# Twelve modulation slabs of the second layer: from among the state-space heads to four places around and behind them

## The chip, the cores and the metric

The kernel runs as one program on 1 core of one Trainium2 chip. The metric is the device time of one execution in microseconds (us), as the median of several runs. TensorE (PE) does the matmuls, VectorE (DVE), ScalarE (ACT) and GpSimd (POOL) the rest, and SyncE (SP) issues most transfers.

## The reference, cut to what matters

Two blocks run one after the other on a sequence of 256 tokens of width 1024. The second block has two layers, and each of them is steered by a conditioning vector `c`:

```
sc_lat = silu(c)
# layer i, from ada_w[i] (1024 x 6144): six vectors of 1024
sh1, s1, g1, sh2, s2, g2 = split(sc_lat @ ada_w[i] + ada_b[i], 6)
xn = modulate(rmsnorm(h, norm_mix_g[i]), sh1, s1)   # h * (1 + scale) + shift
y  = ssd_mixer(xn, ...)             # layer 0: state-space heads
y  = conformer_conv_module(xn, ...) # layer 1: pw1, gate, 31-tap conv, norm, pw2
h  = h + g1 * y
h  = h + g2 * swiglu(modulate(rmsnorm(h, norm_ffn_g[i]), sh2, s2), w_in, w_out)
```

The first half of layer 1's product (`sh1, s1, g1`) is needed at the norm ahead of `pw1`; the second half (`sh2, s2, g2`), which this change moves, only at the norm ahead of the last SwiGLU.

## The kernel before

**Tiles and slabs.** Every weight reaches the chip as a slab of 128 x 2048 float32 (1 MB). SP brings the slabs in the order of the list `STAGES` into a ring of four slots (`ring`, L2571); slab g is issued when TensorE has begun slab g-3. For most weights ScalarE then makes a rounded copy (`hi`, L3091; `hi_swo`, L1141), GpSimd subtracts it from the original in two halves (`lo`, L2469; `lo_swo`, L471), and TensorE multiplies three products per tile: high by high, high by low, low by high. TensorE waits for both halves of GpSimd's subtraction of a slab.

**Modulation slabs.** The 24 slabs of layer 1's `ada_w` are multiplied in plain float32 with `sc_in` as the stationary operand of 32 columns (`ada_into`, L2147), each slab at its own place of the columns, so that all of a group add up in one PSUM bank. ScalarE copies the bank out, TensorE turns it to columns (`columns_of`, L2155) and VectorE adds the bias (`mod_group`). The first twelve are done earlier. The last twelve come one or two to a group of heads: `HEAD_ADA = [2, 1, 2, 1, 2, 1, 2, 1]`, in bank 7.

**State-space heads.** After the convolution of the state-space layer (`read_out(0..3)`, `state(0..7)`) come 32 heads q in 8 groups g of 4. For each head TensorE sums decays (`sums`, L1588), VectorE takes a minimum (`bounded`, L885), ScalarE takes exponentials (`decays`, L1252 and L1258), VectorE multiplies (`head`, L897 and L900), and TensorE multiplies two heads at a time (`two_heads`, L1650). The other slots of TensorE in a group hold two modulation parts, two parts of the gate projection `sz` (`gate_part`, L1601), `tokens_of` (L1623) and `scores_of` (L1631). Once per group VectorE runs `inputs_of` (L859), `combine` (L909, L918) and `split_y` (L926), and ScalarE `turned` (L1223) and `gate_of` (L1242); GpSimd adds squares (`add_squares`, L501). At the end of the heads ScalarE and GpSimd start on the output projection `swo`: `hi_swo(0)` stands at head 28, `hi_swo(1)` at head 30, `hi_swo(2)` and `(3)` behind head 31.

**Behind the heads.** `swo` (8 slabs, L1690), RMS norm, SwiGLU `h0` (22 slabs) and `ho0` (11), RMS norm, `pw1` (8), the depthwise convolution, `pw2` (4), RMS norm, `h1`, `ho1`, the final norm. A norm is `rms_to_T` on TensorE (gate broadcasts L1392, turns L1408), `residual` on VectorE and `rms_to_T` on ScalarE (`row_squares` L1294, `tile_out` L1303), with GpSimd's power in between (L2447). In the convolution VectorE does five channel groups tap by tap (L993), TensorE two through diagonal matrices (`conv_of`, L1765), and `column_sums` (L1746) add up for the norm.

Every engine runs its own list in the order written. Counting semaphores tie them together; nothing reorders.

## Time and profile before

| | us |
|---|---|
| median of 3 runs | 1968.67 (1966.87 to 1974.68) |
| the profiled execution, its own time | 1967.69 |
| span of its trace | 1966.0 |
| TensorE busy | 1867.6 (95%) |
| GpSimd busy | 1295.6 (66%) |
| VectorE busy | 1103.4 (56%) |
| ScalarE busy | 1004.8 (51%) |

The trace starts and ends inside the execution, so its span is 1.69 us shorter than the execution's own time. A busy share is a mean over stages with different limits: what a change in one stage is worth has to be read from that stage.

### The profile page before, as it was taken

To read this page: it belongs to the slowest core of one execution; us is meant where nothing else is said; L and a number is where in the kernel's file an instruction comes from. 1 tells how busy PE (TensorE), PEld (TensorE's weight loads), DVE (VectorE), ACT (ScalarE), POOL (GpSimd) and SP (SyncE) were. 2 spreads that over 40 slices of the span, in tenths; PEclk is the share of its full clock that TensorE was granted. 3 is DMA by queue.
4 is the path that set the end of the run, shared out by engine and by line. 5 is a ranking of instruction groups with operands and counts; after the bars stand their busy time and mean duration, and the time that the engine had idled before them with its cause. 6 is when DMAs were issued, how large, how long until landed. Compare 5 with 4: busy or idle time off the path is not lost.

```text
span 1966.0 us, 34046 instructions
## 1 busy us (share of the span) xinstructions
PE 1867.6 (95%) x13649; PEld 1681.5 (86%) x13649; DVE 1103.4 (56%) x1540; ACT 1004.8 (51%) x1698; POOL 1295.6 (66%) x601
## 2 busy tenths in 40 slices
PE   7989999999999989989999999999999999989997
PEld 7979798887999967979988888877679987979986
DVE  5383236642540065245556755788828983957991
ACT  4664445543444456435663544378745545555542
POOL 8758567787888805837889434300479996728995
PEclk9999999999999999999999999999999999989999
DMA  7435378874555544625554222244445554325552
GB/s 271 151 118 205 108 266 311 310 291 169 193 193 187 196 154 151 257 86 193 192 201 169 87 86 86 86 174 149 151 160 192 192 188 150 135 89 181 192 192 107
DMA packets 49219, 342.33 MB, mean 174 GB/s; under 512 B 5264, under 2 KB 7312, under 8 KB 8144
## 3 DMA queue, kind: packets, MB, share of 16 engines
q1 hardware_dynamic: 47440, 331.02, 46.5%
q0 software_dynamic: 1664, 9.70, 1.3%
q8 instruction: 82, 1.34, 0.3%
q14 instruction: 33, 0.27, 0.0%
HBM read 339.65 MB, written 1.05 MB: 173 GB/s over the span
## 4 chain that ended last, share of the span: by engine, by line
PE 74%; DVE 11%; ACT 5%; POOL 5%; issue 4%; DMA 1%; DVEq 0%; POOLq 0%; SPq 0%; ACTq 0%
PE bank L1953 16%; PE bank L1885 11%; PE bank L1888 11%; PE bank L1891 11%; POOL w_lo L2469 4%; PE bank L1926 2%; PE bank L1929 2%; PE bank L1441 2%; PE bank L1931 2%; PE bank L1438 2%; PE bank L1440 2%; PE bank L1690 2%; ACT arena L1258 1%; PE bank L2139 1%; DVE arena L788 1%
## 5 line engine op out<-in xcount | busy, mean ns | idle before, releaser
L2469 POOL TENSOR_TENSOR w_lo<-ring,w_hi 128x1024 fp32r<-128x1024 f32 x416 | 1014.7, 2466 | 183.6 <-ACT w_hi L3091 165.9
L1885 PE MATMUL bank<-x_hi,w_hi 128*128 128x256 f32 x2176 | 612.2, 281 | 16.9 <-POOL w_lo L2469 13.0
L1891 PE MATMUL bank<-x_lo,w_hi 128*128 128x256 f32 x2176 | 608.2, 280 | 0.0
L3091 ACT ACTIVATE w_hi<-ring 128x1024 fp32r<-128x1024 f32 x460 | 460.8, 1051 | 270.8 <-DMA ring<-slabs_dram 264.0
L1888 PE MATMUL bank<-x_hi,w_lo 128*128 128x256 f32 x1824 | 510.6, 280 | 0.0
L1885 PEld LDWEIGHTS bank<-x_hi,w_hi 128*128 128x128 f32 x2176 | 416.0, 191 | 27.7 <-issue 27.7
L1891 PEld LDWEIGHTS bank<-x_lo,w_hi 128*128 128x128 f32 x2176 | 414.4, 190 | 0.0
L1888 PEld LDWEIGHTS bank<-x_hi,w_lo 128*128 128x128 f32 x1824 | 348.9, 191 | 0.0
L3013 ACT ACTIVATE arena<-bank 128x512 f32<-128x512 f32 (+1 forms) x179 | 98.1, 562 | 262.6 <-PE bank L1891 184.1
L462 POOL TENSOR_TENSOR w_lo<-ring,w_half 128x1024 fp32r<-128x1024 f32 x32 | 78.1, 2447 | 95.1 <-ACT w_half L1132 95.1
L2469 POOL TENSOR_TENSOR w_hi<-ring,w_hi 128x1024 fp32r<-128x1024 f32 x44 | 104.4, 2396 | 45.5 <-ACT w_hi L3091 45.5
L1953 PE MATMUL bank<-w_hi,h_hi 128*128 128x512 f32 x352 | 111.2, 394 | 4.5 <-POOL w_lo L2469 2.7
L788 DVE SCALAR_TENSOR_TENSOR arena<-bank,pt,arena 128x508 f32<-128x508 f32 (+3 forms) x128 | 87.2, 682 | 46.3 <-ACT arena L1147 42.4
L1953 PE MATMUL bank<-w_lo,h_hi 128*128 128x512 f32 x352 | 110.8, 392 | 0.0
L1953 PE MATMUL bank<-w_hi,h_lo 128*128 128x512 f32 x352 | 110.4, 391 | 0.0
L2684 DVE TENSOR_TENSOR arena<-arena 128x256 f32<-128x256 f32 x44 | 95.0, 2158 | 25.3 <-ACT arena L3163 13.9
L1438 PE MATMUL bank<-s_hi,w_half 128*128 128x512 f32 (+1 forms) x288 | 101.8, 353 | 2.4 <-DVE s_lo L704 2.4
L2972 DVE CUSTOM_DVE_ANT_0 arena<-bank,dist 128x512 f32<-128x512 f32 x32 | 22.1, 692 | 142.9 <-PE bank L2359 142.3
L1441 PE MATMUL bank<-s_hi,w_lo 128*128 128x512 f32 (+1 forms) x288 | 99.8, 346 | 0.0
L1440 PE MATMUL bank<-s_lo,w_half 128*128 128x512 f32 (+1 forms) x288 | 99.1, 344 | 0.0
L1888 PE MATMUL bank<-x_hi,w_hi 128*128 128x256 f32 x352 | 98.1, 279 | 0.0
L501 POOL TENSOR_TENSOR dist<-dist,xt 128x512 f32<-128x512 f32 x8 | 10.3, 1286 | 129.4 <-ACT xt L1223 129.4
(378 smaller groups left out, 3698.6 us busy)
## 6 DMA issues: line engine op xcount, KB each, us to landing
ring<-slabs_dram SPq DMA_DIRECT2D x308, 1024.0 KB, 4.8
lnrow<-ln_dram POOLq DMA_DIRECT2D x6, 1024.0 KB, 7.0
arena<-slabs_dram SPq DMA_DIRECT2D x4, 1024.0 KB, 8.6
xt<-xT_dram SPq DMA_DIRECT2D x1, 1024.0 KB, 5.7
xt<-memT_dram SPq DMA_DIRECT2D x1, 1024.0 KB, 11.9
x<-x_dram SPq DMA_DIRECT2D x1, 1024.0 KB, 13.6
arena<-ctx_dram POOLq DMA_DIRECT2D x1, 1024.0 KB, 7.0
lnrow<-ln_dram POOLq DMA_DIRECT2D x2, 512.0 KB, 4.7
```

The lines of the kernel that those rows point to most:

```text
L788: ins = v.scalar_tensor_tensor(out=d3[:, :, lo:hi], in0=s3[:, :, lo + o:hi + o], scalar=pt[:, scw + k * 32 + j:scw + k * 32 + j + 1], in1= ...
L1438: ins = pe.matmul(dst, wh[:, k, :], hi_(k), start=(k == 0), stop=False)
L1440: pe.matmul(dst, wh[:, k, :], lo_(k), start=False, stop=False)
L1441: ins = pe.matmul(dst, wl[:, k, :], hi_(k), start=False, stop=(k == KC - 1))
L1885: ins = pe.matmul(dst, wh[:, k, c], src[0][:, k, :], start=(k == 0 and (ch == 0 or not both)), stop=False, skip_group_check=both)
L1888: ins = pe.matmul(dst, wl[:, k, c], src[0][:, k, :], start=False, stop=False, skip_group_check=both)
L1891: ins = pe.matmul(dst, wh[:, k, c], src[1][:, k, :], start=False, stop=(k == KC - 1), skip_group_check=both)
L1953: ins = pe.matmul(bank[2 * tt + h][:, :], st, w[:, k, h * 512:(h + 1) * 512], start=(first and n == 0), stop=(end and n == 2))
L2469: pool.tensor_tensor(dst[:, c], ring[:, s, c], rounded.bitcast(F32), ALU.subtract).then_inc(S["lo_ready"], 1)
L2684: step(v.tensor_tensor(act[:, u, :], act[:, u, :], val, ALU.mult))
L3013: a.activation(dst, bank[b][:, :] if src is None else src, ACT.Copy if not kw else ACT.Identity, **kw).then_inc(free["act"][b], 1)
L3091: a.activation(w_hi[:, g % RING, c], ring[:, g % RING, c], ACT.Copy) \
```

## The change

The twelve slabs are split. Three are multiplied ahead of the heads, behind the last `state`; one at head 31. The other eight no longer pass through the ring: in four pairs (`TAIL_ADA`) SP brings them to buffers that are free at that time, issued behind the ring's slabs `swo`+5, `ho0`+4, `pw1`+3 and `pw1`+5. TensorE multiplies each pair in one piece (`modulation_aside`): pair 0 first thing in the norm ahead of `h0`, pair 1 first thing in the norm ahead of `pw1`, pair 2 ahead of `conv_of(0)`, pair 3 between the convolution's norm rows and `pw2`. ScalarE copies each out (`tail_kept`), TensorE turns it later (`columns_late`: in `ho0`, in `pw1`, two in `pw2`), and VectorE adds the bias (`mod_group`). Bank 7 is taken early for this, so that states 3 and 7 use bank 1 (`STATE_BANK`). `hi_swo(1)` and the copy of bank 7 move from head 30 to behind head 31.

```diff
-HEAD_ADA = [2, 1, 2, 1, 2, 1, 2, 1]
+HEAD_ADA = [3, 1]
+STATE_BANK = (4, 5, 6, 1)
+TAIL_ADA = [2, 2, 2, 2]
...
-        for _g, _k in enumerate(HEAD_ADA):
-            STAGES.append((f"sa{_g}", [ada_slab(1, _next + u) for u in range(_k)]))
-            STAGES.append((f"sz{_g}", [AT["sz"] + _g]))
-            _next += _k
+        STAGES.append(("sa0", [ada_slab(1, 12 + u) for u in range(HEAD_ADA[0])]))
+        STAGES += [(f"sz{_g}", [AT["sz"] + _g]) for _g in range(8)]
+        STAGES.append(("sa1", [ada_slab(1, 12 + HEAD_ADA[0] + u) for u in range(HEAD_ADA[1])]))
...
+        tail_aside = [[xT, xlat[:, :, :]], [xT, xlat[:, :, :]], [sideT, cut(12288, KC, T)],
+                      [xT, xlat[:, :, :]]]
+        tail_kept = [dist[:, i // 2, (i % 2) * T:(i % 2 + 1) * T] for i in range(4)]
... VectorE
-            mod_group(v, L, 7, 12, 12)
+            mod_group(v, L, 7, 12, sum(HEAD_ADA))
...
             network("h0")
+            mod_group(v, L, 7, TAIL_FROM[0], TAIL_ADA[0])
...
             gated_half(5)
+            mod_group(v, L, 7, TAIL_FROM[1], TAIL_ADA[1])
...
             remainder(KC - 1)
+            mod_group(v, L, 5, TAIL_FROM[2], TAIL_ADA[2])
+            mod_group(v, L, 4, TAIL_FROM[3], TAIL_ADA[3])
... ScalarE
-                if q == SH - 2:
-                    copy_out(7, head_kept, bank[7][:, 0:T])
-                    hi_swo(1)
...
                 if q == SH:
+                    hi_swo(1)
+                    copy_out(7, head_kept, bank[7][:, 0:T])
                     a.wait_ge(S["h0_used"], 1)
                     hi_swo(2)
                     hi_swo(3)
...
                 tile_out(layer, part, 0, 0)
+                if n < 2:
+                    copy_out(7, tail_kept[n], bank[7][:, 0:T])
                 row_squares(n, 3)
...
             diagonals(7, 0, 2 * ROWS - 1)
+            copy_out(2, tail_kept[2], bank[2][:, 0:T])
...
+            copy_out(4, tail_kept[3], bank[4][:, 0:T])
             hi("pw2", 3)
... TensorE
             for g in range(4, SG):
                 state(g)
+            pe.wait_ge(free_of(7), frees(7))
+            modulation_part(0)
             pe.wait_ge(S["conv_done"], L.took("conv_done"))
...
+            def modulation_aside(n, b):
+
+                pe.wait_ge(free_of(b), frees(b))
+                for e in range(TAIL_ADA[n]):
+                    pe.wait_ge(tail_landed[n % 2][e], 16 * (n // 2 + 1))
+                    for k in range(KC):
+                        q = 32 * (k % 4)
+                        ins = pe.matmul(bank[b][q:q + 32, 0:256], sc_at(k, e), tail_aside[n][e][:, k, :],
+                                        start=(e == 0 and k < 4), stop=(e == TAIL_ADA[n] - 1 and k >= 4))
+                fill(ins, b, "act")
...
-                if j < 2:
-                    modulation_part(g, j)
-                else:
+                if j >= 2:
                     gate_part(g, j - 2)
+                if q == SH - 1:
+                    modulation_part(1)
...
-            rms_to_T(xn[0], "h0", 0, 5)
+            def columns_late(n, b):
+
+                pe.wait_ge(free_of(b), frees(b))
+                fill(columns_of(tail_kept[n], b, 0), b, "dve")
+
+            rms_to_T(xn[0], "h0", 0, 5, ada=0)
             network("h0")
-            rows_split("ho0")
-            rms_to_T(xn[1], "pw1", 1, 2)
+            rows_split("ho0", hook=lambda j: columns_late(0, 7) if j == 2 else None)
+            rms_to_T(xn[1], "pw1", 1, 2, ada=1)
...
+                if j == 4:
+                    columns_late(1, 7)
...
+            modulation_aside(2, 2)
             conv_of(0, 0)
...
             marks["conv_rows"] = mark("dve")
-            rows_split("pw2", (x_hi, x_lo), 4, ("w_ready", 1))
+            modulation_aside(3, 4)
...
+            rows_split("pw2", (x_hi, x_lo), 4, ("w_ready", 1), columns_conv)
... SyncE, behind the issue of ring slab g
+                for n, at in enumerate((FIRST["swo"] + 5, FIRST["ho0"] + 4, FIRST["pw1"] + 3,
+                                        FIRST["pw1"] + 5)):
+                    if g == at:
+                        for e in range(TAIL_ADA[n]):
+                            sp.dma_start(tail_aside[n][e], slabs[ada_slab(1, TAIL_FROM[n] + e)]
+                                         .rearrange("p (k c) -> p k c", k=KC)) \
+                                .then_inc(tail_landed[n % 2][e], 16)
```

## Rows read from the trace of the kernel before

**Rows 1.** The page, chain that ended last: shares of the span by engine.
```profile
PE 74%; DVE 11%; ACT 5%; POOL 5%; issue 4%; DMA 1%; DVEq 0%; POOLq 0%; SPq 0%; ACTq 0%
```
**Rows 2.** Windows: PE, PEld, DVE, ACT, POOL busy; clock; DMA share; GB/s.
```profile
1335.66:1352.56 16.90, 16.68 (x130) 12.27 (x129) 14.22 (x21) 13.60 (x35) 1.28 (x1) 1.00 0.51 187
```
**Rows 3.** The chain in order of time, heads (start, us, what).
```profile
1318.12 0.70 DVE xt L918
...
1318.84 0.70 DVE arena L859
...
1335.66 0.70 DVE arena L859
...
1352.56 0.70 DVE arena L859
```
**Rows 4.** Timeline, TensorE: one modulation slab, and one turn to columns.
```profile
1341.61 1.07 PE L2147 MATMUL bank<-ring,sc_in 128*32 128x256 f32 x16
...
1424.02 0.53 PE L2155 MATMUL bank<-small,tri 128*128 128x32 f32 x4
```
**Rows 5.** Timeline, TensorE: start of the heads, and `scores_of` later.
```profile
1274.03 0.84 PE L1623 MATMUL bank<-ident,arena 128*128 128x128 f32 x4 [3.65 <-ACT arena L3013]
1274.66 1.91 PE L1631 MATMUL bank<-arena 128*128 128x256 f32 x4
...
1334.22 1.03 PE L1631 MATMUL bank<-arena 128*128 128x256 f32 x4
```
**Rows 6.** Timeline, GpSimd: end of the heads and `swo`.
```profile
1405.19 5.17 POOL L471 TENSOR_TENSOR w_lo<-ring,w_swo 128x1024 fp32r<-128x1024 f32 x2 [1.28 <-ACT w_swo L1141]
1411.73 1.32 POOL L501 TENSOR_TENSOR dist<-dist,xt 128x512 f32<-128x512 f32 x1 [1.37 <-ACT xt L1223]
1416.98 10.28 POOL L471 TENSOR_TENSOR w_lo<-ring,w_swo 128x1024 fp32r<-128x1024 f32 x4 [3.93 <-ACT w_swo L1141]
...
1444.13 4.75 POOL L471 TENSOR_TENSOR w_lo<-ring,w_swo 128x1024 fp32r<-128x1024 f32 x2
```
**Rows 7.** Timeline, three engines: end of the heads and `swo`.
```profile
1405.80 2.30 DVE L918 TENSOR_TENSOR xt<-xt 128x512 f32<-128x512 f32 x1
...
1413.76 0.60 ACT L1242 ACTIVATE xt<-bank 128x512 f32<-128x512 f32 x1
...
1414.65 1.08 PE L1650 MATMUL bank<-xt,arena 128*64 128x256 f32 x8 [1.80 <-DVE tri L900]
...
1424.38 0.71 PE L1690 MATMUL bank<-w_swo,yT_hi 128*128 128x512 f32 x2
...
1450.21 0.62 PE L1690 MATMUL bank<-w_swo,yT_hi 128*128 128x512 f32 x2
```
**Rows 8.** Timeline: a copy of 128x256 on ScalarE; the norm ahead of `h0` on TensorE.
```profile
1403.77 0.40 ACT L3013 ACTIVATE tri<-bank 128x256 f32<-128x256 f32 x1
...
1458.51 1.05 PE L1392 MATMUL bank<-ident,mod 128*128 128x128 f32 x8
1459.78 1.18 PE L1408 MATMUL bank<-ident,arena 128*128 128x128 f32 x8 [0.22 <-DVE arena L569]
```
**Rows 9.** Timeline, VectorE and TensorE: convolution and start of `pw2`.
```profile
1703.80 0.48 DVE L970 SCALAR_TENSOR_TENSOR arena<-bank,pt,arena 128x256 f32<-128x256 f32 x1
...
1706.93 12.05 PE L1765 MATMUL bank<-arena 128*128 128x256 f32 x62 [1.43 <-ACT arena L1335]
...
1736.30 1.19 PE L1953 MATMUL bank<-w_hi,x_hi 128*128 128x512 f32 x2 [2.60 <-DVE x_lo L1045]
```
**Rows 10.** ScalarE behind a pair of slabs aside, issued at 430 us; waits of 425:470.
```profile
442.51 2.01 ACT L3091 ACTIVATE w_hi<-ring 128x1024 fp32r<-128x1024 f32 x2 [6.27 <-DMA ring<-slabs_dram]
...
451.37 2.01 ACT L3091 ACTIVATE w_hi<-ring 128x1024 fp32r<-128x1024 f32 x2 [3.43 <-DMA ring<-slabs_dram]
...
PE bank L1953 <- POOL w_lo L2469: 0.3, 1, 0.3
```
**Rows 11.** Windows: the first matmuls behind the norm ahead of `h0`.
```profile
1467.26:1472.40 5.14, 5.14 (x24) 5.14 (x25) 2.05 (x6) 3.39 (x6) 2.84 (x2) 0.51 0.58 204
```

More of the change, by code:

```diff
@@ L106 @@
         STAGES.append((_name, [AT[_name] + u for u in range(2 * FC if _name == "f0" else _n)]))
-assert _next == 24
+TAIL_FROM = [12 + sum(HEAD_ADA) + sum(TAIL_ADA[:n]) for n in range(5)]
+assert TAIL_FROM[4] == 24
 SOURCE = [s for _name, _from in STAGES for s in _from]
@@ L213, in build @@
         landed = [ctx.enter_context(nc.semaphore(f"slab_landed{s}")) for s in range(RING)]
+        tail_landed = [[ctx.enter_context(nc.semaphore(f"tail_landed{s}{e}")) for e in range(2)]
+                       for s in range(2)]
         aside_landed = [ctx.enter_context(nc.semaphore(f"aside_landed{s}")) for s in range(2)]
@@ L810, in states @@
                 if g >= 4:
-                    v.wait_ge(free["act"][4 + g % 4], marks["states"][4 + g % 4] + g // 4)
+                    b = STATE_BANK[g % 4]
+                    v.wait_ge(free["act"][b], marks["states"][b] + g // 4)
                 for d in range(2):
@@ L1205, in state @@
             def state(g):
[L1207 removed]
+                copy_out(STATE_BANK[g % 4], h0T[:, g, :])
             read_out(0)
@@ L1395, in gate, with rms_to_T @@
                 fill(ins, b, "act")
-            def rms_to_T(src, stage, *row_of):
+            def rms_to_T(src, stage, *row_of, ada=None):
                 marks.setdefault("res", []).append(mark("dve"))
+                if ada is not None:
+                    modulation_aside(ada, 7)
                 for tt in range(NT):
@@ L1556, in state @@
             def state(g):
-                b = 4 + g % 4
+                b = STATE_BANK[g % 4]
                 pe.wait_ge(S["xw_ready"], L.took("xw_ready"))
@@ L1567, in state, with modulation_part @@
                 fill(ins, b, "act")
+            def modulation_part(n):
+                for u in range(HEAD_ADA[n]):
+                    ins = ada_into(7, slab(f"sa{n}", u).rearrange("p (k c) -> p k c", k=KC),
+                                   3 * n + u, n == 0 and u == 0, n == 1)
+                if n == 1:
+                    fill(ins, 7, "act")
             read_out(0)
@@ L1605, in gate_part @@
                     fill(ins, 3, "act")
-            def modulation_part(g, u):
-                if u < HEAD_ADA[g]:
-                    place = sum(HEAD_ADA[:g]) + u
-                    if place == 0:
-                        pe.wait_ge(free_of(7), frees(7))
-                    ins = ada_into(7, slab(f"sa{g}", u).rearrange("p (k c) -> p k c", k=KC),
-                                   place, place == 0, place == 11)
-                    if place == 11:
-                        fill(ins, 7, "act")
+            def modulation_aside(n, b):
[7 more added lines that the diff above has]
+                fill(ins, b, "act")
             def tokens_of(g):
```

6 lines of the change are left out of this document (4 added, 2 removed).

## The prediction

> **What bounds the kernel now.** I read the page's chain first: TensorE carries 74% of it, VectorE 11%, ScalarE and GpSimd 5% each [rows 1]. So most stages are TensorE's, and the reader is to ask which of the stages that this change touches are not. Second came the windows over the heads: in a group that holds two modulation slabs TensorE is busy 16.68 us of 16.90, VectorE 14.22, ScalarE 13.60 [rows 2]. That looks like a TensorE bound and is not one. Third, the chain in order of time through the heads has VectorE and ScalarE pieces alone, and VectorE's `inputs_of` (L859) returns every 16.82 us over a stretch with one modulation slab and every 16.90 us over the next, which has two [rows 3]. A slab takes TensorE 1.07 us [rows 4]; if TensorE set the pace, the two spacings would differ by that and not by 0.08. Fourth, the timelines of the stages between `swo` and `pw2`, where I looked for what stands right ahead of each place to which a slab goes.
>
> **The change part by part.** All terms are against the span of 1966.0 us and its own time of 1967.69, which stands 1.0 us below the median of 1968.67.
>
> *Eight slabs leave the heads.* TensorE loses 8.6 us of work (8 by 1.07), which lies beside the loop of VectorE and ScalarE. What comes back is at most the 0.08 by which a two-slab group was longer [rows 3]: I take -0.1. The bounds are 0 and, for the four two-slab groups, -0.3.
>
> *Three slabs ahead of the heads.* TensorE is idle for 3.65 us there, waiting for ScalarE's copies [rows 5]; three slabs take 3.2 us [rows 4] and fit. Their ring slabs are issued while `read_out` runs and have landed. The idle time had a price: `scores_of`, 1.03 us elsewhere, takes 1.91 right behind it [rows 5], so TensorE's clock was at the lower level. With the gap filled I expect 1.03 again, and the first `bounded` waits for it: -0.9 us, and the chain behind it starts that much earlier. Bounds: 0 (the clock falls anyway) and -0.9; I take the upper one, since no idle time of that length would be left. States 3 and 7 in bank 1 cost nothing: `read_out(1)` gave that bank up before, and `sums(1)` comes after the copy of state 7.
>
> The Trainium skill, page "TensorE: Matmul & The Clock Gate", section on the clock gate, says that the clock is at half its rate after idleness and at full rate after sustained work. By that rule this term is the whole 0.9, while the row alone, which shows one gap and one slow stretch behind it, would allow anything down to 0.
>
> *The end of the heads.* Now the dearest step. Three things meet. (1) TensorE stands idle 1.80 us ahead of the last `two_heads` [rows 7], which waits for VectorE's last product. The slab at head 31 uses 1.07 of it, so by TensorE alone the gain could be 0.7. (2) VectorE is late there because GpSimd works on `swo`'s slab 1: L918 takes 2.30 us beside it [rows 6, 7] and 0.70 in the heads [rows 3]. With `hi_swo(1)` moved behind head 31 that loss of 1.6 goes, and ScalarE's list, which follows VectorE, is 1.6 earlier. (3) But GpSimd's work on slab 1, 5.17 us from 1405.19, now starts behind `gate_of(7)`. That ends at 1414.36 [rows 7], less 1.6 is 1412.8; GpSimd starts when the first half of the copy is done (a copy takes 2.01 [rows 10]), with the hand-over at about 1413.9. From there GpSimd has to run without a pause: slab 1 (5.2), the squares of L501 (1.3), and then everything that took it from 1416.98 to 1448.88 (31.9) [rows 6]. That ends at 1452.3. TensorE wants slab 7 at 1450.21 [rows 7], and needs GpSimd's both halves. So TensorE becomes GpSimd's follower in `swo`: +2.1 us. It waits first at slabs 1 and 2 (by its own pace it wants slab 2 at 1423.7, which is 1424.38 [rows 7] less 0.7; 1413.9 and 5.2, 1.3 and 5.1 make 1425.5) and last at slab 7. Queued behind it are only `h0`'s first slabs on GpSimd, which have the whole norm as cover. Bounds: -0.7 (GpSimd keeps up), and +3.3 if every half of slabs 4 to 7 takes 2.58 as those of slab 1 do and not 2.37. I take +2.1.
>
> *Pair 0, in the norm ahead of `h0`.* TensorE ends `swo` at 1458.51 and does its gate broadcast (1.05); 0.22 us later it turns the first half of the rows [rows 8]. The pair stands ahead of both: 2 by 1.07 is 2.14, less the 0.22, is 1.9. Then ScalarE's copy of bank 7, 0.40 us [rows 8], stands between `tile_out` and the last `row_squares`, for which VectorE, GpSimd's power and the second half of the rows wait. Nothing hides either: +2.3. Bounds: 1.9 (the copy is hidden) and 2.5 (nothing of the 0.22 is left).
>
> *Pair 1, in the norm ahead of `pw1`*, is the same sequence: +2.3.
>
> *Four turns to columns* (`ho0`, `pw1`, two in `pw2`) stand in stretches where TensorE is the chain. The one that exists starts at 1424.02 and the next matmul at 1424.38 [rows 4, 7]: 0.36 each, +1.4. Bounds: 0 and 4 by 0.53. VectorE's `mod_group`, one small operation, stands at places where it waits anyhow, but for the one behind `gated_half(5)`, which is inside the next term's cover.
>
> *Pair 2, ahead of `conv_of(0)`.* Bank 2 is free at 1704.3, when `gated_half(6)` ends, and TensorE's idle time ahead of the convolution is 1.43 us [rows 9], waiting for ScalarE's diagonals. 2.14 less 1.43: +0.7, and it reaches the end of the convolution, since `column_sums` stand right behind. Bounds 0 and 1.4.
>
> *Pair 3, ahead of `pw2`.* The idle time is 2.60 us, but two matmuls of 512 take 1.19 us right behind it, against 0.62 to 0.71 in `swo` [rows 7, 9]: the clock is low. At the lower level the pair takes 4.3 us, 1.7 more than the gap; at full rate it is hidden. Its work in the gap may also bring the clock back earlier. I take +0.8, the middle; the bounds are +1.7 and -1.3 (hidden, and the clock back by as much as the 2.60 earlier, which saves half of it).
>
> *The transfers.* The eight slabs stood in the ring's stream; now a pair goes in between. The trace has such a pair at 430 us: the ring slab behind it is copied after 6.27 us of waiting where its neighbours wait 3.43, so 2.8 us late, and TensorE waits 0.3 us for GpSimd in all [rows 10]. For the pair in `ho0` I take that 0.3. In `swo` the slabs wait for GpSimd anyway, and in `pw1` ScalarE copies them after they have landed, paced by TensorE: 0 there. Bounds 0 and 4 by 2.8.
>
> **Sum:** -0.1 -0.9 +2.1 +2.3 +2.3 +1.4 +0.7 +0.8 +0.3 = +8.9 us. The span comes to 1974.9, its own time to 1976.6, the median to 1977.5. The low ends, without the transfers, give +0.6 (-0.3 -0.9 -0.7 +1.9 +1.9 +0 +0 -1.3), the high ends +13.5 (0 +0 +3.3 +2.5 +2.5 +2.1 +1.4 +1.7): 1969 to 1982.
>
> **The rivals.**
>
> *Pairs collide with the stream.* One mechanism: each of the four pairs pushes the next ring slab back by 2.8 us, as at 430 us [rows 10], and GpSimd has no slack to take it. It decides from the point where the slab's arrival and not ScalarE's place in its list starts the copy. For it: `pw1` gets two pairs within three slabs, and GpSimd needs 4.75 to 5.17 us of a slab's 5.44 (3.43 of waiting and 2.01 of copying) [rows 6, 10]. Against: TensorE lost 0.3 and not 2.8 to the pair at 430 us. Price 4 by 2.8 less the 0.3 counted: +10.9, so 1988, slower than before.
>
> *The clock stays up.* Behind the norm ahead of `h0` the first 5.14 us of matmuls run at a granted clock of 0.51, which is the level of 1.2 GHz [rows 11]; that costs half of it, 2.6 us. The pairs put 2.14 us of work on TensorE in each of the norms. If that holds the clock at 2.4 GHz, 2.6 us come back at `h0`, about as much at `pw1` and at `pw2`: -7.8, so 1970. Against: the pair stands at the start of the norm, where TensorE was busy anyhow, and the idle stretch ahead of the second turn is as long as before. The same rule of the Trainium skill's page "TensorE: Matmul & The Clock Gate" (section on the clock gate) would give this result if the pairs broke up the idle stretch.
>
> *The heads are TensorE's.* If the busy share is right and the chain wrong, eight slabs by 1.07 come off: -8.5, so 1969, no change. With the high clock and a GpSimd that keeps up in `swo` on top the kernel would be faster by over 0.5%. Against: the even spacing [rows 3].
>
> *Nothing new in `swo`.* GpSimd keeps up: -0.7 in place of +2.1, so 1974.7. It lies inside the forecast's range.
>
> **How the numbers follow.** The forecast, with 1974 to 1981 as its own range, has a chance of 0.5; the colliding pairs 0.17; the clock 0.12; the heads 0.11; something else, on either side, 0.1. 0.5% is 9.8 us, about what a measurement of this kernel can tell from no change: 1958.8 to 1978.5. A third of the forecast's own chance lies above that, and the colliding pairs, with a part of the rest: slower 0.35. Faster gets 0.09, out of the heads and the rest; 0.56 remains for within. The range that leaves out 2 in 10 is 1968 to 1985: it takes in the clock and the heads, and half-way collisions.
>
> **What the changed profile would show.** `inputs_of` still every 16.8 us though TensorE has about 1.1 to 2.1 us less work in a group; `scores_of` of the first group near 1.03 us; L918 of `combine(6)` at 0.70; GpSimd without a gap from the start of slab 1 to the end of slab 7 of `swo`, and TensorE waiting for L471; in the norms ahead of `h0` and `pw1` L2147 behind the last matmul, and the turns L1408 1.9 us later than now after it; a low clock behind each norm. It is wrong if TensorE doesn't wait for L471 in `swo`, if the norms don't get longer by 2, if a stage waits for a transfer, or if the spacing in the heads moves.

## The result: 8.7 us slower, of which the heads cost the most

The kernel before takes 1971.43 us in these runs (median of 22; 1962.34 to 1985.02), the changed one 1978.58 us (22 runs, 1971.81 to 1987.25). The ratio is 1.0044, with a 95% interval of 1.0031 to 1.0056, which is +8.7 us on 1971.4 (6.1 to 11.0); the two medians by themselves differ by 7.2. The forecast was 1977.5 in a range of 1968 to 1985, from a sum of +8.9. The total agrees, but by luck. One step of the sum fell: the heads, which were to change by -0.1 us, got 4.6 us longer in this profile and 3.6 in a second one, and other terms that were put too high made room for it.

The profiled execution of the changed kernel took 1986.46 us (span 1984.7), 18.7 more of span than before. That is one execution, and it has to be split by stage. The stages run from the start of the first or last matmul of a line to that of the next, in us:

| stage | before | after | forecast |
|---|---|---|---|
| start to last `state` | 1270.0 | 1275.9 | 0 |
| last `state` to first `sums` | 6.0 | 5.2 | -0.9 |
| heads, first to last `sums` | 126.0 | 130.6 | -0.1 |
| to the last `swo` matmul | 56.3 | 57.2 | +2.1 |
| norm ahead of `h0` | 9.0 | 10.9 | +2.3 |
| `h0` | 123.1 | 123.4 | 0 |
| `ho0` | 60.3 | 60.7 | +0.4 +0.3 |
| norm ahead of `pw1` | 9.6 | 10.9 | +2.3 |
| `pw1` | 46.7 | 48.5 | +0.4 +0.7 |
| convolution, to the last `column_sums` | 23.5 | 23.3 | |
| to `pw2` | 5.9 | 6.0 | |
| `pw2` | 24.4 | 22.8 | +0.8 +0.7 |
| norm ahead of `h1` | 10.3 | 10.7 | 0 |
| `h1` to the end | 194.9 | 198.7 | 0 |

The changed stages, from the last `state` to `h1`, grew by 9.0 us. The other 9.7 lie in code that nobody changed. Most of them come and go between executions of the same kernel, as is shown further down: a network stage of 22 slabs runs at one of two paces, 4 us apart.

The page's chain hardly moved [rows 1]. TensorE has two points more and VectorE two fewer, and transfers (DMA) still have 1%:

```profile
PE 76%; DVE 9%; POOL 6%; issue 4%; ACT 4%; DMA 1%; DVEq 0%; POOLq 0%; SPq 0%; ACTq 0%
```

**The heads.** Windows over the changed kernel: first the whole of the heads, then three stretches of 16.8 us. The columns are those of [rows 2]; the last three are clock, DMA share and GB/s.

```profile
1281.10:1411.70 130.60, 112.97 (x698) 87.80 (x697) 104.92 (x153) 103.54 (x264) 11.75 (x8) 0.93 0.21 77
1314.70:1331.50 16.80, 14.90 (x86) 11.57 (x86) 13.47 (x20) 12.68 (x34) 0.71 (x1) 0.90 0.17 63
1331.50:1348.30 16.80, 14.74 (x104) 11.60 (x100) 14.21 (x22) 13.59 (x36) 1.27 (x1) 1.00 0.17 63
1348.30:1365.10 16.80, 14.90 (x90) 11.50 (x86) 14.13 (x21) 13.11 (x34) 1.27 (x1) 0.90 0.17 63
```

TensorE has 191 matmuls fewer than the kernel before (698 against 889) and the stage is longer. These matmuls are twelve slabs of 16: eight leave the heads for good, three now stand ahead of the first `sums` and one behind the last. The clock column points to the reason: the granted clock was 0.99 over the heads of before and is 0.93 here, in turn 0.90 and 1.00 in the three stretches. The chain in order of time shows what the low clock catches (start, us, what):

```profile
1286.62 5.14 PE bank L1628 x16
...
1301.63 2.38 PE bank L1677 x24
...
1317.77 4.07 PE bank L1677 x24
...
1326.58 0.70 DVE arena L867
...
1351.98 4.07 PE bank L1677 x24
...
1360.79 0.70 DVE arena L867
...
1386.18 4.07 PE bank L1677 x24
...
1395.00 0.70 DVE arena L867
```

L1628 is `gate_part`, 3.45 us at full rate. L1677 is `two_heads`, 2.38 at full rate. L867 is `inputs_of`, now 34.21 us per two groups against 33.72 before [rows 3]. The lines by engine over the heads name TensorE's idle time ahead of `two_heads`, and what VectorE's `bounded` (L893) waits for, which is `sums` (L1615). In the kernel before these were 3.2 us and 5.9 us (columns: busy us, mean ns, idle us before it and its releaser):

```profile
L1677 PE MATMUL bank<-xt,arena 128*64 128x256 f32 x112 | 17.8, 445 | 13.7 <-DVE tri L908 13.7
```
```profile
L893 DVE TENSOR_TENSOR arena<-bank,arena 128x512 f32<-128x512 f32 x31 | 21.4, 691 | 12.4 <-PE bank L1615 11.8
```

**Ahead of the heads** TensorE's timeline has the three slabs in one piece, and the copy's gap of 3.65 us [rows 5] is down to 0.90; `scores_of` takes 1.03 and not 1.91:

```profile
1276.24 2.80 PE L2190 MATMUL bank<-ring,sc_in 128*32 128x256 f32 x48
1279.94 0.63 PE L1650 MATMUL bank<-ident,arena 128*128 128x128 f32 x4 [0.90 <-ACT arena L3063]
1280.41 1.03 PE L1658 MATMUL bank<-arena 128*128 128x256 f32 x4
```

**The end of the heads and `swo`.** GpSimd's timeline, which answers to [rows 6], then VectorE's L926 (it was L918 at 2.30 us, [rows 7]), then TensorE's waits over 1411 to 1470 (us in all, times, longest):

```profile
1422.57 4.72 POOL L478 TENSOR_TENSOR w_lo<-ring,w_swo 128x1024 fp32r<-128x1024 f32 x2 [9.85 <-ACT w_swo L1153]
1427.25 1.75 POOL L508 TENSOR_TENSOR dist<-dist,xt 128x512 f32<-128x512 f32 x1
...
1449.91 4.75 POOL L478 TENSOR_TENSOR w_lo<-ring,w_swo 128x1024 fp32r<-128x1024 f32 x2 [0.23 <-ACT w_swo L1153]
...
1455.88 4.76 POOL L478 TENSOR_TENSOR w_lo<-ring,w_swo 128x1024 fp32r<-128x1024 f32 x2
```
```profile
1414.61 0.69 DVE L926 TENSOR_TENSOR xt<-xt 128x512 f32<-128x512 f32 x1
```
```profile
PE bank L1717 <- POOL w_lo L478: 1.4, 3, 0.5
```

From slab 1 at 1422.57 to the end of slab 7 at 1460.64 GpSimd pauses 0.23 us: `swo` now has GpSimd's pace, as forecast.

The table puts 0.9 us too much on the heads here, and 0.9 too little on `swo`. A fourth slow `two_heads`, 3.83 us from 1404.01 and not on the chain, makes TensorE's last `sums` late: it starts 16.7 us behind the last `inputs_of` and not 15.8 as in the kernel before. GpSimd and VectorE don't wait for it. Without that the heads would stand at +3.7 and `swo` at +1.8. The second execution of the changed kernel has only three slow `two_heads`, its last `sums` 15.8 us behind the last `inputs_of`, and 129.7 and 57.9 us for the two stages.

**The norm ahead of `h0`** on TensorE: the pair in two pieces (L1641), the first turns (L1425) with nothing idle ahead of them, the second turns, and the first matmul of `h0`:

```profile
1469.19 1.07 PE L1641 MATMUL bank<-xt,sc_in 128*32 128x256 f32 x16
1470.08 1.05 PE L1641 MATMUL bank<-xlat,sc_in 128*32 128x256 f32 x16
...
1472.05 1.04 PE L1425 MATMUL bank<-ident,arena 128*128 128x128 f32 x8
...
1477.16 1.18 PE L1425 MATMUL bank<-ident,arena 128*128 128x128 f32 x8 [3.18 <-DVE arena L576]
1479.75 0.55 PE L1928 MATMUL bank<-x_hi,w_hi 128*128 128x256 f32 x1 [1.41 <-DVE x_lo L584]
```

**Ahead of the convolution and of `pw2`** the pairs stand where TensorE waited 1.43 and 2.60 us [rows 9]:

```profile
1721.43 1.07 PE L1641 MATMUL bank<-xt,sc_in 128*32 128x256 f32 x16
1722.32 1.05 PE L1641 MATMUL bank<-arena,sc_in 128*32 128x256 f32 x16
1723.30 12.05 PE L1799 MATMUL bank<-arena 128*128 128x256 f32 x62
...
1749.76 1.94 PE L1641 MATMUL bank<-xt,sc_in 128*32 128x256 f32 x16
1751.46 1.17 PE L1641 MATMUL bank<-xlat,sc_in 128*32 128x256 f32 x16
1752.56 0.74 PE L1996 MATMUL bank<-w_hi,x_hi 128*128 128x512 f32 x2
```

The pair ahead of `pw2` starts at the low level of the clock (1.94 us for the first slab) and ends at the high one, and `pw2` begins at full rate: 0.74 us for its first two matmuls against 1.19 before.

### The profile page after: what moved, and what is told of

Read it like the earlier page. It is cut to its first block, busy times and chain, and to the rows that moved or that the text cites. A ratio compares the mean times of both kernels' runs of the same rounds, so it can differ in the third digit from the quotient of the medians.

```text
span 1984.7 us, 34114 instructions
## 1 busy us (share of the span) xinstructions
PE 1881.9 (95%) x13665; PEld 1695.6 (85%) x13665; DVE 1092.5 (55%) x1544; ACT 1006.1 (51%) x1702; POOL 1292.3 (65%) x601
## 4 chain that ended last, share of the span: by engine, by line
PE 76%; DVE 9%; POOL 6%; issue 4%; ACT 4%; DMA 1%; DVEq 0%; POOLq 0%; SPq 0%; ACTq 0%
PE bank L1996 16%; PE bank L1928 12%; PE bank L1931 11%; PE bank L1934 11%; POOL w_lo L2512 4%; PE bank L1455 2%; PE bank L1458 2%; PE bank L1457 2%; PE bank L1969 2%; PE bank L1974 2%; PE bank L1972 2%; PE bank L1628 1%; PE bank L1677 1%; PE bank L2182 1%; DVE arena L795 1%
## 5 line engine op out<-in xcount | busy, mean ns | idle before, releaser
L508 POOL TENSOR_TENSOR dist<-dist,xt 128x512 f32<-128x512 f32 x8 | 10.7, 1335 | 131.0 <-ACT xt L1235 131.0
```

## The experiments

Theory after the result: the slabs that left the heads had kept TensorE's clock up there, and the rest of the loss lies in `swo` and the norms. The rivals were that the pairs cost most of it, by their work or their transfers, and that something else in the heads (the ring's new order, the later `hi_swo(1)`) made them longer.

### The heads filled again

```diff
+                if j < 2 and (j == 0 or g % 2 == 0):
+                    heads_filler(1)
                 if j >= 2:
                     gate_part(g, j - 2)
```

`heads_filler(1)` makes the matmuls of one slab from data that is in place, and nobody reads what they write.

> The changed kernel, with eight matmuls of one slab's size put back into each TensorE slot of the heads that held a modulation slab before (12 slots; they use data that is there, write columns that nobody reads, and bring no transfer). Clock theory (the emptied slots let TensorE's clock fall in the heads, and the last-but-one products of two heads then run at half rate on the path): the heads, from the first sum to the last, go back from 130.6 us to 126 or 127, two_heads at 2.4 us each time, granted clock 1.00 in the heads, total 4 to 5 us under the changed kernel (ratio to the kernel before 1.002). Rival (the heads are longer because of the bank that states 3 and 7 share, or the new order of the ring's slabs): 130 to 131 us as in the changed kernel, ratio 1.0045. Second rival (TensorE's work sets the pace of the heads): longer than 131.

Measured: 1974.03 us, ratio to before 1.0013 (0.9993 to 1.0033), 3.1 thousandths or 6 us below the changed kernel's; the two intervals still overlap a little (1.0033 and 1.0031). The profile is sharper. The windows over its heads give 126.0 us and a clock of 1.00, and the idle time ahead of `two_heads` is back at 3.2 us:

```profile
1275.20:1401.20 126.00, 119.07 (x890) 88.77 (x889) 104.20 (x153) 102.36 (x261) 10.92 (x8) 1.00 0.22 82
```

The transfers in the heads are those of the changed kernel (share 0.22 against 0.45 before), and so are the ring's order, bank 1 and the place of `hi_swo(1)`; so none of these made the heads longer. Work that nobody reads made the stage 4.6 us shorter. Other profiles bear this out: in the five with all of these slots empty the heads take 128.7, 129.3, 129.7, 130.6 and 130.6 us, and in the six with slabs or fillers in all of them 126.0 each time. `swo`, where nothing was filled, takes 57.9 us here.

### The pairs left out

The pairs' transfers, matmuls, copies, turns and additions are gone; one copy on VectorE fills the eight slabs' columns from another group, so eight twelfths of the second half of the modulation are not computed.

```diff
-            rms_to_T(xn[0], "h0", 0, 5, ada=0)
+            rms_to_T(xn[0], "h0", 0, 5)
...
-            modulation_aside(2, 2)
...
-            modulation_aside(3, 4)
```

> The changed kernel without its four pairs: their transfers, matmuls, copies, turns and additions are left out, and eight of the modulation columns are filled by one copy on VectorE from others. It shows the first half of the change alone. My sum (pairs and turns cost 4.5 to 7.5 us behind swo): ratio 1.000 to 1.002, with heads at 130 us, swo waiting for GpSimd as in the changed kernel, the norms back at 8.8 to 9.6 us, pw1 to convolution 46.7. Rival (the pairs cost nothing net, since they also shorten pw2 by 1.7 and the rest is the heads): ratio 1.004.

Measured: 1977.1 us, ratio 1.0036 (1.0020 to 1.0053). Without any of the pairs' work the kernel is 0.8 thousandths, 1.6 us, below the changed one, which the two intervals can't tell from nothing. The sum of 4.5 to 7.5 us that I expected of the pairs missed; the rival, that they cost nothing net, fits better. The norms gain (9.4 and 9.3 us against 10.9 and 10.9), and `pw2` gives more than half of it back. There the clock is low again (TensorE, start of `pw2`):

```profile
1739.69 1.19 PE L1985 MATMUL bank<-w_hi,x_hi 128*128 128x512 f32 x2 [2.60 <-DVE x_lo L1054]
1740.68 1.06 PE L1985 MATMUL bank<-w_lo,x_hi 128*128 128x512 f32 x2
```

`pw2` takes 24.7 us here and 22.8 with the pair. The heads are long without any pair (129.3 us), so that part of the loss is not the pairs'. That they cost most of the rest isn't borne out either, but the times alone would leave room for a few us.

### `hi_swo(1)` earlier

```diff
                 if q < SH:
                     decays(q)
+                if q == SH - 1:
+                    hi_swo(1)
...
-                    hi_swo(1)
                     copy_out(7, head_kept, bank[7][:, 0:T])
```

> The changed kernel with the copy of swo's slab 1 on ScalarE one step earlier, right behind the exponentials of head 31. GpSimd theory (swo is GpSimd's: it ends when slab 7's subtraction ends, which is fixed by the start of slab 1): GpSimd starts slab 1 about 3.2 us earlier (1.3 of table load, 0.6 of gate, 1.3 of squares), swo ends 1.5 to 2.5 us earlier relative to the last sums, until the transfer of slab 6 (landed 3.4 us late behind pair 0) or TensorE itself is the bound; ratio 1.003. Rival (VectorE pays: its last two products meet GpSimd's work at the port, two_heads 15 comes later): no gain, two_heads 15 waits for VectorE by 1 to 3 us, ratio 1.0045 or more.

Measured: 1973.32 us, ratio 1.0020 (1.0002 to 1.0038); `swo` 55.7 us against 57.2. GpSimd starts slab 1 at 8.5 us behind the last `sums` (10.9 in the changed kernel, 11.7 in its second execution; 3.2 us earlier was expected), and TensorE waits 0.3 us for it, while L926 stays at 0.69. The ratio fell by more than `swo` explains. The heads took 128.7 us in this profile, in code that the edit doesn't touch; what the rest of the difference is, beyond the spread of the runs, isn't shown.

### `hi_swo(1)` late, in the kernel before

```diff
-                if q == SH - 2:
-                    copy_out(7, head_kept, bank[7][:, 0:T])
-                    hi_swo(1)
...
                 if q == SH:
+                    hi_swo(1)
+                    copy_out(7, head_kept, bank[7][:, 0:T])
```

> The kernel before with one part of the change: ScalarE's copy of swo's slab 1 and of bank 7 behind head 31 and not at head 30. GpSimd theory: TensorE waits for GpSimd's subtraction in swo, GpSimd runs without a gap from slab 1 on; from the last sum to the last product of swo 57 to 58 us and not 56.3, while L918 at the end of the heads falls from 2.30 to 0.70 us. Ratio 1.000 to 1.001. Rival (VectorE's gain of 1.6 us at the end of the heads is worth more, since TensorE stood idle 1.8 there and has no modulation slab to do in this kernel): 55 to 56 us, ratio 0.999.

Measured: 1968.38 us, ratio 1.0016 (1.0004 to 1.0029), +3.2 us of time; `swo` 57.9 us against 56.3, so +1.7 in the profile. The waits name GpSimd once more:

```profile
PE bank L1689 <- POOL w_lo L471: 3.1, 3, 2.6
```

So this one move, with that of bank 7's copy, does what the forecast said (+2.1 was between the two). GpSimd starts slab 1 at 11.7 us behind the last `sums`, as in the second execution of the changed kernel, and `swo` takes as long as there.

### The pairs in the middle of the norms

```diff
                 for tt in range(NT):
                     gate(*row_of, tt)
+                    if tt and ada is not None:
+                        modulation_aside(ada, 7)
```

Both pairs also got another buffer for one of their slabs, and pair 0 was issued behind ring slab `h0`+2.

> The changed kernel with pairs 0 and 1 multiplied later in their norms, in TensorE's idle stretch behind the second gate broadcast, ScalarE's copy behind the second tile out; pair 0 and 1 lie in another buffer, and pair 0 is brought two slabs into h0's stream. Place theory (the pair costs what stands behind it in TensorE's list, not its work): the norm ahead of h0, from the end of swo to the first matmul of h0, goes from 10.6 us to 8.8, the one ahead of pw1 from 10.9 to 9.4; ratio 1.0025. If the clock is held as well, the matmuls behind the norm run at full rate from the start, another 2 us each: ratio 1.001. Rival (work on TensorE costs the same wherever it stands in the norm, or pair 0 lands too late): norms at 10.5 or more.

Measured: 1976.17 us, ratio 1.0033 (1.0017 to 1.0048). The two norms came out apart. TensorE in the norm ahead of `pw1`:

```profile
1660.94 1.07 PE L1641 MATMUL bank<-xt,sc_in 128*32 128x256 f32 x16
1661.83 1.05 PE L1641 MATMUL bank<-xlat,sc_in 128*32 128x256 f32 x16
...
1666.43 0.35 PE L1928 MATMUL bank<-x_hi,w_hi 128*128 128x256 f32 x1 [1.41 <-DVE x_lo L584]
1666.62 0.28 PE L1931 MATMUL bank<-x_hi,w_lo 128*128 128x256 f32 x1
```

It takes 8.9 us instead of 10.9, and `pw1` starts at full rate. Ahead of `h0` the pair had not landed, and the norm took 13.0:

```profile
1466.70 1.42 PE L1641 MATMUL bank<-xt,sc_in 128*32 128x256 f32 x16 [2.24 <-DMA xt<-slabs_dram]
```

### The kernel before with its idle places filled

```diff
                     gate(*row_of, tt)
+                    if tt:
+                        filler(7, 2)
...
                 state(g)
+            filler(0, 3)
...
             marks["conv_rows"] = mark("dve")
+            filler(4, 2)
```

`filler(b, n)` makes the matmuls of n slabs, never read: two slabs' worth in each norm, three ahead of the heads, two ahead of `pw2`.

> The kernel before, with nothing of the change, and idle TensorE time filled by matmuls that nobody reads: three slabs' worth ahead of the heads, two in each of the three RMS norms behind the second gate broadcast, two ahead of pw2. Clock theory (what matters of a slab on TensorE is that it fills an idle stretch): first sum 5.1 us behind the last state and not 6.0, the matmuls behind each norm at full rate from the first, so h0 with its last product 1 to 2.6 us shorter than 123.1, pw1 to the convolution 46.7 to about 45, pw2 24.4 to 22.7, the norms themselves not longer; 6 to 9 us in all, ratio 0.996. Rival (the clock falls in the norms anyway, or the filler delays the turns): 0.999 to 1.001.

Measured: 1966.23 us, ratio 0.9997 (0.9982 to 1.0013): nothing that can be told. Single places moved as the rival "the clock stays up" wants: last `state` to `sums` 5.2 us, `pw1` 45.2 (46.7 before), `pw2` 21.8 (24.4). But `h0`, where the forecast put 2.6 us of clock price, took 123.4 against 123.1, though its matmuls start at full rate. TensorE finishes 119.97 us after its start (122.27 before), and then waits. The timeline at the end of `h0`, VectorE and TensorE:

```profile
1581.69 2.25 DVE L2698 CAST h_hi<-arena 128x256 f32 x1 [0.16 <-DVE arena L2697]
...
1583.49 0.28 PE L1904 MATMUL bank<-x_lo,w_hi 128*128 128x256 f32 x1
1584.06 2.36 DVE L2699 TENSOR_TENSOR h_lo<-arena,h_hi 128x256 f32 x1
...
1587.15 0.71 PE L1966 MATMUL bank<-w_hi,h_hi 128*128 128x512 f32 x2 [3.38 <-issue]
```

VectorE's split of the last product, slow beside GpSimd (2.25 and 2.36 us; 0.29 and 0.43 a moment later), ends at 1586.42, and `ho0` waits 3.38 us where it waited 0.79 before. A gain at the start of `h0` turns into a wait at its end. The trace names no releaser for that wait ("issue"). That it is VectorE is read from the order: its split is the last to end of what `ho0` reads; GpSimd's subtraction ended 0.28 us before it.

### All remedies together

The changed kernel with the heads filled, `hi_swo(1)` early, both pairs in the middle of their norms (pair 0 in a buffer that is free at `swo`+5), and a filler in the third norm.

> The changed kernel with what the first four runs point to: filler in the heads' empty slots, slab 1 of swo copied behind the exponentials of head 31, pairs 0 and 1 in the idle stretch of their norms (pair 0 in a buffer that is free early, issued behind swo's slab 5 again), and filler in the norm ahead of h1. If the stages add up: heads 126.0, swo 55.7 to 56, norm ahead of h0 8.9 with the first matmuls at full rate, ahead of pw1 8.9, h1's matmuls at full rate; 9 to 13 us under the changed kernel, ratio to the kernel before 0.997 to 0.999. Rival (stages don't add: the clock that is held in one place falls in the next, or spread of the convolution eats it): 1.001 to 1.002.

Measured: 1967.3 us, ratio 0.9999 (0.9988 to 1.0010). The stages: heads 126.0, `swo` 55.1, norms 9.0 and 8.9, `pw2` 22.8. It gives the 9 us back and no more: none of the versions beats the kernel before by what can be measured.

### Fewer matmuls in the heads of the kernel before

Does the kernel before get slower by leaving work out? In this one the eight modulation slabs of groups 1 to 6 are multiplied for one of eight tiles only.

```diff
-                for k in range(KC):
+                for k in range(1 if few else KC):
...
-                                   place, place == 0, place == 11)
+                                   place, place == 0, place == 11, 2 <= place < 10)
```

> This is the kernel before with one thing taken away: of the eight modulation slabs in the heads' groups 1 to 6, only the first of their sixteen-matmul pieces is made (one of eight contraction tiles, two passes), the other seven are left out; so the last eight places of the modulation get wrong numbers. Transfers, ring, waits and all other work stay. TensorE has some 7.5 us less to do, and nothing is added anywhere. Theory (the empty slots let TensorE's granted clock fall, and the late two_heads holds the loop of VectorE and ScalarE back): the heads get longer although work left: between 128 and 131 us from the first sum to the last, against 126.0 before, the granted clock in them below 0.97, two_heads in some groups near 4 us; the whole kernel is slower than before, at a ratio of 1.001 to 1.003. Rival A (the heads lost 4.6 us through the new order of the ring's slabs, or through hi_swo(1), which moved): the heads stay at 126.0 and the ratio is within 0.001 of 1. Rival B (TensorE sets the pace of the heads): the heads take about 119 to 124 us, ratio 0.997 or below.

Measured: 1970.97 us, ratio 0.9998 (0.9979 to 1.0016), heads 126.0 us at a clock of 1.00. The theory's numbers missed, and the measured ones are those that rival A (a cause elsewhere in the changed kernel) had put. Against rival A stands the filled kernel above, which keeps all else of the change and has its heads at 126.0. The lines by engine say how far the edit went: the idle time ahead of `two_heads` came to 5.5 us, not 13.7, and at most 1.2 at a time, since one piece alone takes 0.55 us of the slab's 1.07. Rival B falls here: 112 matmuls are gone and the heads don't get shorter by 0.1 us.

```profile
L1650 PE MATMUL bank<-xt,arena 128*64 128x256 f32 x112 | 15.2, 392 | 5.5 <-DVE tri L900 5.5
```

### None of them

```diff
+                    if 2 <= place < 10:
+                        ins = pe.matmul(bank[7][0:32, 256:258], sc_at(0, place), w[:, 0, 0:2],
+                                        start=False, stop=False)
+                        begun(ins, True)
+                        return
```

> The kernel before with the matmuls of eight modulation slabs (groups 1 to 6 of the heads) left out altogether; a matmul of two columns, written to a part of the bank that nobody reads, stands in the place of each and releases its ring slot. The last eight places of the modulation are missing from the result. It goes further than the run that left one piece in eight: there TensorE's longest idle time ahead of two_heads was 1.2 us, because a single piece still took 0.5 us, and the heads stayed at 126.0 us with the granted clock at 1.00. Here the idle time should reach the changed kernel's 1.9 us. Theory (idle times of 1.9 us in the heads let the granted clock fall, and the slow two_heads holds the loop back): heads 128.5 to 131 us, granted clock over them 0.93 to 0.97, two_heads above 3.5 us in some groups, ratio 1.001 to 1.003, though less is computed than before. Rival A (the 4.6 us come from something else in the changed kernel, such as the ring's order or the later hi_swo(1)): heads 126.0, clock 1.00, ratio within 0.001 of 1. Rival B (TensorE's work sets the pace): heads under 124 us.

Measured: 1970.49 us, ratio 1.0008 (0.9989 to 1.0028); heads 126.5, clock 0.97. By lines, idle ahead of `two_heads` (L1655 here) is 8.7 us; in the chain one slow `two_heads` stands in the middle:

```profile
L1655 PE MATMUL bank<-xt,arena 128*64 128x256 f32 x112 | 16.1, 410 | 8.7 <-DVE tri L900 8.7
```
```profile
1345.68 4.07 PE bank L1655 x24
```

The heads and the ratio missed the theory's ranges; the clock is at the end of its range. What came is the mechanism at a small size: one fall of the clock, `inputs_of` 34.2 us behind the one two groups earlier, and +0.5 us where the least that I expected was 2.5. The idle times ahead of `two_heads` reach 1.55 us at most and not the 1.90 of the changed kernel. With the others this makes a series (idle us ahead of `two_heads`, slow `two_heads` in the chain, heads): 3.2, none, 126.0; 5.5, none, 126.0; 8.7, one, 126.5; 13.7, three, 130.6 (128.7 to 130.6 in the five profiles). Its last step is the changed kernel, which differs in more than these slots. The edit keeps the first two slabs in group 0, and the changed kernel loses its first 1.6 us in the stretch right behind them.

### The filler in the first group alone

```diff
-                if j < 2 and (j == 0 or g % 2 == 0):
+                if j < 2 and g == 0:
                     heads_filler(1)
```

> The changed kernel with the filler (a slab's worth of matmuls that nobody reads) in two slots of the first group of the heads alone; the ten others stay empty. The changed kernel's heads lie 4.6 us over the 126.0 of before: 1.6 us of it before the second group's inputs_of, where the first gate_part runs at half the clock, 1.0 at the first slow two_heads, 0.5 and 0.6 at the next two, 0.9 in the end. Theory (each place pays for the idle time right ahead of it): the first gate_part takes 3.45 again and the heads 128 to 129.5 us, that is 1.6 less plus perhaps part of the 1.0; the later slow two_heads of about 4.07 us stay. Rival (one fall of the clock at the start makes all the later ones, and the loop stays at full rate once it has begun at it): heads 126.0 to 126.5, no two_heads over 2.5 us.

One execution, 1978.3 us beside 1977.17 for the kernel before: heads 129.4, the number that the theory said. The chain:

```profile
1281.13 3.45 PE bank L1628 x16
...
1294.46 4.07 PE bank L1677 x24
...
1328.68 4.07 PE bank L1677 x24
```

`gate_part` runs at full rate again and the slow `two_heads` stay, so the first fall does not make the later ones. But the theory's 1.6 us did not come back: with the first `gate_part` at full rate, the first `two_heads` behind 1.90 us of idle time is slow instead, and the third `inputs_of` comes 27.7 us behind the first `sums`, as in the changed kernel (26.0 in the kernel before). And 129.4 lies inside the 128.7 to 130.6 us that these heads take with all slots empty. Nor is every idle time of 1.90 us paid for. All seven waits ahead of `two_heads` in these heads are about 1.90 us or more, and two to four of them are followed by a slow one; the first of these is the fourth `two_heads` in both profiles of the changed kernel, the sixth in the one without pairs and the eighth in the one with the early `hi_swo(1)`. What picks the places stays open.

### Both kernels once more

> The changed kernel once more, unchanged, for a second profile. It asks two things. (1) Do the heads come out as in the first profile (130.6 us, two_heads of 4.07 in every second group)? I expect 129 to 132. (2) In the profiles so far each 22-slab network stage makes either 179 or 172 of its equal matmuls in 20 us at the same granted clock of 1.00 and without waits; the changed kernel had 172 in the last one, the kernel before 179. Theory: which of the two a stage gets is settled anew in each execution, so the second profile shows another combination in at least one of the stages. Rival: it belongs to the kernel's instruction order, and the second profile shows the same counts in all stages.

> The kernel before once more, unchanged, for a second profile. The heads should take 126.0 us again. Of the matmuls in 20 us of each 22-slab network stage (179, 179, 179 in its first profile at 900 us, at h0 and at h1) the theory that the pace is settled anew in each execution allows 172 in any of them; the rival, that it belongs to the instruction order, says 179 in all.

Measured: the changed kernel took 1977.77 us (heads 129.7), the kernel before 1976.24 (heads 126.0). Windows of 20 us in the middle of a network stage, TensorE's matmuls in the second pair of brackets: the changed kernel's first profile at `h1`, the kernel before at `h0` in its first and in its second profile.

```profile
1817.00:1837.00 20.00, 20.00 (x172) 20.00 (x171) 17.98 (x10) 10.73 (x15) 17.52 (x8) 1.00 0.59 205
```
```profile
1500.00:1520.00 20.00, 20.00 (x179) 20.00 (x178) 18.31 (x10) 9.92 (x16) 18.60 (x8) 1.00 0.54 185
```
```profile
1500.00:1520.00 20.00, 20.00 (x173) 20.00 (x172) 18.04 (x12) 11.48 (x16) 17.18 (x8) 1.00 0.53 189
```

The same kernel, the same stage, the same clock, no wait, and 179 matmuls in one execution and 173 in the next: the stage is 123.1 us long in the one and 127.4 in the other. So the pace is settled in each execution. The first profile of the changed kernel had 172 at 900 us and at `h1`; its second has 179 in all three stages, and takes 4.3 us less up to the last `state` and 4.1 less from `h1` to the end. That is 8.3 of the 9.7 us that unchanged code took more. From the last `state` to `h1` and without `h0` the kernel before took 378.0 and 380.8 us, the changed one 386.7 and 386.4: +8.7 and +5.6. In the second pair of profiles the heads are at +3.6, `swo` at +1.5, the norms at +1.8 and +1.7, `pw2` at -1.3.

## Why the forecast was right in the total and wrong in a step

*Eight slabs leave the heads: -0.1, measured +4.6, and +3.6 in the second profiles. The step that failed.* That TensorE doesn't set the pace of the heads was right and is shown twice (112 matmuls less: no change; the slabs' work put back: no loss). What failed is the sentence that their 8.6 us lie beside the loop and that at most 0.08 a group comes back. Its bounds, 0 and -0.3, held no loss. I priced the work that left and not the idle time that it leaves. The slabs stood in front of `two_heads`, where TensorE waits for VectorE's last product; without them that wait is 1.9 us a group instead of up to 1.1. The granted clock falls to the level of 1.2 GHz in about every second group, `two_heads` takes 4.07 instead of 2.38, and since the next `sums` stand behind it on TensorE, VectorE's `bounded` gets them late. Counted from the first `sums`, 1.6 us are lost by the `inputs_of` at 1308.76 (1302.03 before), where `gate_part` took 5.14 behind 3.3 us of idle time, then 1.0, 0.5 and 0.6 at the three slow `two_heads`, and 0.9 at the end, which `swo` gets back. The term also counted eight slabs where twelve leave the stretch between the first and the last `sums`; the other four were priced only where they arrive. The row for it was among those that I had read: behind the gap ahead of the heads `scores_of` took 1.91 and not 1.03 [rows 5], and I used the price there but not 20 us later.

The Trainium skill, page "TensorE: Matmul & The Clock Gate", section "HAM oscillation — how this bites in real kernels", describes such a loop: the engine waits in each turn for its data, the clock is throttled again in each, and the price is paid every time and not once. The trace agrees in kind only (0.90 and 1.00 by turns). Here the wait is for VectorE and not for a transfer, it is 1.90 us and shorter than those of that loop, and the clock falls in about every second turn.

*Three slabs ahead of the heads: -0.9, measured -0.9 (6.01 and 5.15 us).* Right, down to `scores_of` at 1.03.

*The end of the heads: +2.1, measured +0.9 in the table, +1.8 with the boundary set right, +1.5 in the second profiles.* The mechanism is right: L926 at 0.69, GpSimd with one pause of 0.23 us to the end of slab 7, TensorE waiting for L478. The move in the kernel before cost 1.7, and `swo` with the heads refilled is at +1.6. The term was a little high: GpSimd's first slab takes 4.72 us and not the 5.2 of the forecast.

*Pairs 0 and 1: +2.3 each, measured +1.9 and +1.3, and +1.8 and +1.7 in the second profiles.* The term was too high: two slabs in a row take 1.87 us and not 2.14, since the second starts 0.89 us behind the first (1469.19, 1470.08, 1471.06). No run shows what ScalarE's copy costs by itself.

*Four turns: +1.4, and transfers: +0.3.* `ho0` is +0.5 with one turn. In `pw2` two turns and the pair together are -1.7. `swo`'s slab 6 came late by its transfer and cost GpSimd 0.23 us. In `ho0` ScalarE waits 5.91 us for the slab behind the pair, where it waits 3.49 for the one ahead of it, and TensorE doesn't wait for it. No transfer shows in TensorE's waits.

*Pair 2: +0.7.* Not shown: `pw1` with it is +1.8, but the same stage takes 46.7 to 49.6 us in the six profiles with neither pair nor filler, and the convolution 20.8 to 27.0 us in all profiles. What this pair costs stays open.

*Pair 3: +0.8, measured -1.7 with the two turns.* The sign was wrong. What the low bound of -1.3 stood for ("hidden, and the clock back earlier") was the case, and the first profile goes beyond the bound (the second has -1.3): the pair runs partly at the low level inside the gap and `pw2` starts at full rate. `pw2` takes 22.7 to 22.8 us in all seven profiles with the pair and 24.1 to 24.7 in the six with neither pair nor filler ahead of it.

*The rivals.* The colliding pairs did not happen; the clock did not stay up behind the norms of `h0` and `pw1` (0.55 us for the first matmul), as forecast; the heads are not TensorE's. The rival that was missing is the one that came: a slower clock in a stage that TensorE doesn't bound.

The misses are +4.7 (heads) and +0.7 (`pw1`) on one side, -1.2, -0.4, -1.0 and -3.2 (`swo`, the two norms, `pw2` with its turns) on the other, and small ones; 0.9 us of the first and of `swo`'s are the boundary between these two. The total came out because they cancel, which is luck. The medians themselves say less than the sum: the forecast started from the 1968.67 of 3 runs, and 22 runs put the kernel before at 1971.43.

## What to carry to other kernels

Before you take work from an engine that isn't the bound, ask what idle time it leaves and what stands behind that on the same engine; for TensorE read the granted clock of the stage before and after, since slots that look like ballast may hold it up. Price a gain in the clock only up to the next engine: in `h0` 2.3 us came back on TensorE and went into a longer wait ahead of `ho0`. Compare a stage over several profiles before you credit an edit with a change of 1 us in it. And split two profiles by stage before comparing spans: here half of the difference lay in code that was the same.

## What the runs showed of the hardware

- The granted clock fell again and again in a loop whose idle times are short: in the changed kernel's heads behind 1.90 us ahead of `two_heads`, in about every second group. In the kernel before, where that idle time is at most 1.1 us, and 1.8 once at their end, it didn't.
- The same stream of matmuls of 128x256 runs at 179 or at 172 to 173 in 20 us, which is 112 or 116 ns each, at a granted clock of 1.00 and without waits. Which of the two a stage of 22 slabs gets changes between executions of one kernel. It makes 4 us a stage (123.1 and 127.4 us for `h0`). How much of the spread of the runs it is, and what settles it, stays open.
- Behind a plain float32 slab the next one starts after 0.89 us, though the slab by itself takes 1.07. With one tile of eight left of a slab, the next matmul starts after 0.55 us.
- VectorE's two splitting operations of 128x256 took 2.25 and 2.36 us beside a subtraction on GpSimd that ran until 1586.14, and 0.29 and 0.43 a moment later without one (the kernel with its idle places filled).
